# A weight stream whose units are cut at partition 120, in a hybrid decoder block on eight cores

### Which function is being tuned?

```python
def reference(x, positions, ...):
    h = rmsnorm(x, norm_mix[l])
    proj = h @ w_in[l]
    ...                                   # y_a: sparse attention; y_b: a state space layer
    merged = sigmoid(ga) * (y_a @ w_proj_a[l]) + sigmoid(gb) * (y_b @ w_proj_b[l])
    x = x + merged @ w_out[l]
    h2 = rmsnorm(x, norm_ffn[l])
    up = causal_dwconv(h2 @ w_up[l], conv_w[l], conv_b[l])
    gate, val = jnp.split(up, 2, axis=-1)
    x = x + (silu(gate) * val) @ w_down[l]
    return rmsnorm(x, norm_final)
```

### What was edited?

From unit O0 on (74 units: O, UP and DN) a weight unit is loaded by two transfers in place of one, partitions 0 to 119 and partitions 120 to 127, both on SyncE's queue. Each raises the slot's semaphore by 16, so that those units count as two uses.

```diff
 AHEAD = 3
+SPLIT_FROM = INDEX["O0"]
+MAIN = 120
@@
             s = min(range(first), key=lambda i: (free[i], i))
-            uses[s] += 1
+            uses[s] += 1 if n < SPLIT_FROM else 2
@@
-                    sp.dma_start(slots[s][:], wst[n]).then_inc(w_in[s], 16)
+                    if n < SPLIT_FROM:
+                        sp.dma_start(slots[s][:], wst[n]).then_inc(w_in[s], 16)
+                    else:
+                        sp.dma_start(slots[s][0:MAIN], wst[n][0:MAIN]).then_inc(w_in[s], 16)
+                        sp.dma_start(slots[s][MAIN:P], wst[n][MAIN:P]).then_inc(w_in[s], 16)
```

### What did one profiled run look like?

How to read it: one execution, slowest core, us unless ns; L and a number is a source line. 1 busy time by engine, 2 the same in 40 slices (tenths; PEclk the granted TensorE clock), 3 DMA queues, 4 the chain that set the end, 5 groups by cost and what they waited for, 6 DMA issues and landing times.

```text
span 310.7 us, 10124 instructions; the slowest of 8 cores (301.2 to 310.7 us)
## 1 busy us (share of the span) xinstructions
PE 243.8 (78%) x4477; PEld 208.4 (67%) x4477; DVE 155.0 (50%) x368; ACT 79.1 (25%) x147; POOL 85.6 (28%) x200
## 2 busy tenths in 40 slices
PE   0499717499997969967999988888796776878792
PEld 0388505388896957654866875778696775778791
DVE  0641399799729902698552401133563765470005
ACT  2695100943013064362333215200100000001000
POOL 0687872964970000000029990000000000000000
PEclk9999966779999987997799996999997999999798
DMA  7999305829966969999968868779888988999200
GB/s 165 331 329 278 128 0 123 285 70 239 261 188 187 290 224 315 291 276 320 271 220 277 250 205 267 237 275 278 316 272 285 311 287 295 269 301 308 73 4 35
DMA packets 21919, 72.52 MB, mean 233 GB/s; under 512 B 2587, under 2 KB 5147, under 8 KB 21875
## 3 DMA queue, kind: packets, MB, share of 16 engines
q1 hardware_dynamic: 21587, 71.85, 73.3%
q10 hardware_dynamic: 288, 0.03, 0.1%
HBM read 70.54 MB, written 1.33 MB: 231 GB/s over the span
## 4 chain that ended last, share of the span: by engine, by line
PE 53%; DVE 15%; POOL 14%; issue 11%; DMA 3%; ACT 2%; POOLq 0%; DVEq 0%; ACTq 0%
PE bank L1077 17%; PE bank L1104 7%; PE bank L809 6%; POOL xo L143 4%; POOL sm L150 4%; PE bank L781 3%; PE bank L782 3%; PE bank L783 3%; POOL sm L143 3%; POOL tmpg L146 3%; DMA pre<-in_pre 3%; PE bank L840 3%; DVE sm L155 2%; PE bank L994 2%; PE bank L1002 2%
## 5 line engine op out<-in xcount | busy, mean ns | idle before, releaser
L1077 PE MATMUL bank<-h,w 128*64 128x66 f32 x1408 | 45.9, 226 | 14.4 <-issue 13.8
L1077 PEld LDWEIGHTS bank<-h,w 128*64 128x64 f32 x1408 | 44.1, 141 | 16.0 <-issue 15.2
L781 PE MATMUL bank<-hh,wh 128*128 128x512 f32 x64 | 27.9, 436 | 13.7 <-DVE wl L1132 13.7
L146 POOL TENSOR_TENSOR tmpg<-xo,mul 128x128 f32<-128x128 f32 x24 | 9.1, 406 | 69.8 <-DVE xo L1354 69.2
L782 PE MATMUL bank<-hl,wh 128*128 128x512 f32 x64 | 27.1, 423 | 0.0
L783 PE MATMUL bank<-hh,wl 128*128 128x512 f32 x64 | 26.8, 419 | 0.0
L1104 PE MATMUL bank<-gg,w 128*64 128x64 f32 x704 | 23.1, 231 | 4.6 <-issue 4.6
L809 PEld LDWEIGHTS bank<-hn,w 128*64 128x64 f32 x640 | 21.1, 141 | 8.3 <-issue 7.9
L1104 PEld LDWEIGHTS bank<-gg,w 128*64 128x64 f32 x704 | 22.6, 146 | 5.0 <-issue 5.0
L781 PEld LDWEIGHTS bank<-hh,wh 128*128 128x128 f32 x64 | 13.5, 211 | 18.1 <-DVE wl L1132 15.2
L809 PE MATMUL bank<-hn,w 128*64 128x66 f32 x640 | 23.1, 228 | 0.0
(11 more groups left out here) (244 smaller groups left out, 447.4 us busy)
## 6 DMA issues: line engine op xcount, KB each, us to landing
w<-in_wst SPq DMA_DIRECT2D x122, 512.0 KB, 5.5
x<-in_xT SPq DMA_DIRECT2D x4, 512.0 KB, 10.4
uo<-uo_scr SPq DMA_DIRECT2D x8, 156.0 KB, 9.1
pre<-in_pre SPq DMA_DIRECT2D x1, 1010.0 KB, 9.3
u_scr<-uraw SPq DMA_DIRECT2D x1, 880.0 KB, 5.0
uc<-u_scr SPq DMA_DIRECT2D x1, 880.0 KB, 11.2
mask<-in_mask SPq DMA_DIRECT2D x1, 528.0 KB
cst<-in_cst SPq DMA_DIRECT2D x1, 327.5 KB, 12.6
```

Of the source, the lines that this page charges most:

```text
L146: self.inc(self.unit.tensor_tensor(o, x, y, op))
L781: M.matmul(out, s_hi, m_hi, start=first, stop=False)
L1077: ins = M.matmul(out[cols, 0:NQ], w[:, k, cols], x_[:, NQ * k:NQ * k + NQ], start=(k == 0), stop=(k == KT - 1), skip_group_check=True)
```

### How long did it take before?

| | before |
|---|---|
| median of 3 runs | 311.45 us (311.13 to 315.36) |
| the profiled execution | 312.51 us, span 310.7 us (slowest core; the others 301.2 to 307.9) |
| granted TensorE clock by core | 0.870 to 0.935 |
| TensorE busy | 243.8 us (78%), 4477 matmuls and 4477 weight loads |
| chain that ended last | PE 53%, DVE 15%, POOL 14%, issue 11%, DMA 3% |
| instruction packets on queue q8 | 35, 0.57 MB |
| output and up units, 200 to 280 us | TensorE busy 61.8 of 80 us, DMA share 0.83 to 0.91, 273 to 296 GB/s |
| last ten us of loads, 280 to 290 us | TensorE busy 6.5 us, DMA share 0.85 |
| after them, 290 to 311 us | TensorE busy 14.9 us, DMA share 0.05 |

### What did the forecast say?

The last unit's landing was taken to bound the kernel: stream to 291 us, TensorE to 293 against 303.5 (284.5 alone), 10.5 us less at best, 9.5 kept for remaining pauses. From 311.45 us that gave 302, range 297 to 315.

### Faster or slower?

The edit cost 4.6% of the run time.

The changed kernel takes 327.56 us (median of 3 runs, 326.65 to 336.71) against 311.45 us; the ratio is 1.0463, 95% interval 1.0273 to 1.0652. All eight spans moved together: 301.2 to 310.7 us before, 317.2 to 324.9 us after.

A forecast was written before the change was run, and what follows sets the result against it.

The forecast's parts named there:

- The pauses are instruction blocks queued behind weights: TensorE's pauses after every 128 matmuls, 19.2 us in all, are instruction blocks waiting in line behind weight packets under way.
- Eight engines carry 9 rows in place of 8: In the weight stream from O0 on, with one more transfer per unit and the same bytes, eight engines carry a ninth row.
- Most of the 19.2 us goes: Most of TensorE's pauses would go, so that TensorE alone would end at 303.5 - 19 = 284.5 us.
- The stream slows by 0.04 us a unit, engine-bound at nine rows for eight: Weight stream, some 74 units: 1.82 x 0.91 x 9/8 = 1.86 us per unit, 0.04 more.
- the share of 0.91: The DMA share, used as a factor in the forecast's time per unit, 1.82 x 0.91 x 9/8 = 1.86 us.
- The last unit must land before TensorE can end: End of kernel: the stream ends near 291 us and TensorE a unit or so later, near 293 us, against 303.5.

### Why was the prediction wrong?

The forecast was 302 us, from 311.45: most of TensorE's pauses of 19.2 us in all would go, while the weight stream slowed by 0.04 us a unit. The kernel took 327.56 us.
Step by step:

- *The pauses are instruction blocks queued behind weights.* Borne out as far as the runs go. With two units in flight in place of three, the pauses before TensorE's first wait for weights fell from 0.81 to 0.40 us for each 128 matmuls. With longer packets they grew: with the 120 rows alone, where TensorE never waited for weights, they came to 23.1 to 32.7 us in place of 10.8 to 19.4.
- *Eight engines carry 9 rows in place of 8.* Borne out in part, by the count of small packets: 518 more, 74 x 7, so the 120 rows run on 15 engines and the 8 rows on eight. With the 120 rows alone there are 2513, exactly 74 fewer than before. Which eight take the small part, and so how many carry nine rows, no trace shows.
- *Most of the 19.2 us goes.* Wrong. That the blocks would come over an engine without weights was an assumption that no row bore out. The pauses stayed at 19.2 us on the slowest core, 15.1 to 31.8 us over all; with nothing but the 120 rows on fifteen engines they were 23.1 to 32.7 us. Between 200 and 275 us of the changed kernel, 82 of 102 instruction packets on the eight cores start 1 to 4 ns after a packet of the weights' queue ends, where instants spread evenly would do so 24% of the time. Before the change it was 93 of 112. So most of them, it seems, still go over engines that carry weights. Their own length says so too: 16 KB took a median of 0.92 to 0.96 us before and 1.18 to 1.25 us after. The whole gain of 19 us was void.
- *The stream slows by 0.04 us a unit, engine-bound at nine rows for eight.* Wrong by a factor of about ten; this is the step that made it slower and not just no faster. It took the length of a packet, in the share of 0.91, as fixed, where the cut lengthened it from 194 to 214 ns in the mean to 238 to 252, and 512 KB took 0.38 us more. Even a stretch by 1/8, nine rows in place of eight, would have been too little: it was about 1/5, for another reason. And for the ninth row alone the term of 0.04 us was too small: whole units with the 8-row transfer beside them, 1/16 more bytes, took 2.01 to 2.08 us a turn.
- *The last unit must land before TensorE can end.* Right, and it is how the loss came out. The last load moved from between 274.8 and 286.2 us to between 304.2 and 310.8 us. The first ten microseconds or so of that were slack, since the down stage ended 13.3 to 19.2 us after it; now it ends 5.7 to 7.6 us after it, about one landing and one unit's work. The stream of before ended at 290.1 us on the slowest core and not near 288, so this sum began 2 us too early.

The slower packets reach TensorE by two ways. Where the stream ends late, TensorE waits for weights (0 to 10.6 us, and up to 20.7 with units cut at partition 64, which took 327.19 us in one run). Where it doesn't, the blocks seem to wait longer behind longer packets: with the cut at partition 112 in place of 120 the kernel took 321.76 us with pauses of 22.9 to 31.0 us and hardly a wait for weights.

Not settled: what makes the packets longer when a unit is cut at 120, why the cut at 112 lengthens a unit's turn by 14% in the kernel and by less when nothing else runs, and which engines carry the instruction blocks. On die 0 (cores 0 to 3) TensorE's granted clock was 0.87 in place of 0.93. There the output, up and down stages grew by 12 to 21 us, TensorE's busy time in them from 76 to 78 us to 89 to 93, and pauses and waits together by no more than 6 us. It isn't what sets the time: die 1, at 0.92 to 0.93 after against 0.870 to 0.885 before, was busy for less and paused or waited for 17 to 24 us more, and lost as much (320.6 to 324.1 against 303.2 to 307.9 us), as seven of the eight cores end waiting for the last weights.

### What carries over to other kernels?

Keep a transfer to SBUF at all 128 partitions, and cut it by columns if it must be cut: with nothing but the weights moving, column halves ran at 277 GB/s against 225 to 233 for cuts at partitions 120 and 64. When a plan rests on a resource being freed (here an engine for instruction blocks), find in the trace that the user of it is really there before its pauses are counted as gain. And when the sum takes a share of busy time over into the changed kernel, ask whether the change leaves a packet's own length alone; here the median packet (159 ns) stood next to the shortest one (156), so the length could only get worse.

### What did the runs show of the hardware that was not expected?

- The stride of the partitions matters and not only their count: transfers of 64 partitions gave 233 GB/s as contiguous halves and 290 as every second partition.
- One load fewer in flight halves TensorE's pauses and still loses. With three units in flight a unit took 5.4 us from issue to landing, and TensorE, which takes 4.0 us for 128 matmuls, paused 0.81 us for each 128; with two it was 4.7 us, and 0.40 us as long as TensorE had weights in stock. But two in flight moved 512 KB in 2.31 to 2.52 us where three took 1.78 to 1.87, so that the whole kernel took 7.7% longer.
